# Twenty-eight modulation blocks moved from TensorE to VectorE in a two-layer diffusion-transformer kernel

## The chip, the cores and the metric

The kernel runs on one core of one Trainium2 chip. The metric is device time in microseconds, the median of three runs. Times in rows are counted from the start of the profiled span.

## The reference, cut to what matters

Two layers work on 256 latent and 256 context tokens of width 1024. Each layer draws six modulation vectors (shift, scale and gate for the mixer and for the feed-forward) from two condition vectors, one for the latent tokens and one for the context:

```
mod     = silu(c)     @ w_mod[l] + b_mod[l]      # 1024 x 6144 weights
mod_ctx = silu(c_ctx) @ w_mod[l] + b_mod[l]
x = x + g1 * mixer(rms_norm(x) * (1 + sc1) + sh1)
x = x + g2 * square(relu(modulate(x, sh2, sc2) @ w_ff1)) @ w_ff2
```

The context rows are updated in the first layer only. In layer 1 only shift and scale of the mixer's input are needed for them.

## The kernel before, in words

**Split products.** A dense product in float32 is made of three TensorE passes: every block of weights (1024 x 256, 1 MB) is split into a high part, which ScalarE copies out (L1381 in the feed-forward), and a low part, which VectorE subtracts (L1830). Both parts are written outside the ring, except for step 2, whose low part stays in its ring slot.

**The ring.** Blocks of weights come through a ring of three slots (`SLOTS = 3`). `weight_plan` lists them in order; block n takes the slot of block n - 3, and SyncE issues the loads in that order (L1199). Before each it waits until the block n - 3 is used up: a feed-forward block when its low half is split off, a modulation block when its product is done.

**The feed-forward of layer 0.** It has 32 steps (`FF_STEPS`), numbered f: steps 0 to 7 and 16 to 23 multiply by `w_ff1` (called ff1 steps here; two products of 24 matmuls), steps 8 to 15 and 24 to 31 by `w_ff2` (ff2 steps; one product of 48 matmuls). Steps 0 and 1 run together in `ff_first`; every later step has 48 matmuls of 512 columns (L1075 to L1077). The engines go through the steps in fixed order:

- ScalarE at step f: hidden block 2f (relu L1391, square L1395), high parts of step f + 2 (L1381, after TensorE has ended step f), hidden block 2f + 1.
- GpSimd squares each hidden block (L2444), and VectorE takes the low part from that (L1838).
- VectorE at step f: hidden block 2f, low parts of step f + 2 (L1830, two halves of 1024 columns), hidden block 2f + 1; in an ff2 step, in place of the hidden blocks, the residual (L2287).

**The modulation.** In the feed-forward of layer 0 the plan puts a modulation block behind nearly each step's block: four of layer 0 and 24 of layer 1 (`extra`; one step in seven from step 4 on goes without). TensorE multiplies it behind the step after, `modulation(key)`: eight matmuls with 32 columns of conditions as weights and 256 columns of `w_mod` moving (L586). For each pack of four or eight blocks (`PACKS`, `FF_PACKS`) ScalarE then copies the rows out of PSUM (L1328), TensorE turns them into columns (L605), and VectorE adds the bias (L1862). The last block stands behind step 31, and the last pack is turned in layer 1.

**The end of the layer.** SyncE issues the loads of layer 1's first three blocks, and behind the third, `("in", 1, "hq")`, the spill of the rows of X (L1231). VectorE's L1780 in the norm of layer 1 waits for the spill.

Of the kernel before, what the change touches and what calls it, by code (L numbers as in the profile page):

```python
# [74 lines left out]
def extra(l, stage, i):  # L75

    if l:
        return []
    if stage == "ff":
        j = i - 4 - (i - 4) // 7  # L80
# [6 lines left out]

IN_EXTRA = ("hq", "hv", "rq", "rk")

PACKS = [(0, 8, 4), (0, 12, 4), (0, 16, 4), (0, 20, 4), (1, 0, 8), (1, 8, 8), (1, 16, 8)]  # L90


def pack_of(key):
# [7 lines left out]
    l, b, n = pack  # L101
    return "mod", l, b + n - 1


FF_PACKS = {4: PACKS[3], 13: PACKS[4], 22: PACKS[5]}

FIRST = 4
FIRST_TILES = [(name, j) for name in ("hff", "hfb") for j in range(2)]
# [100 lines left out]
def build(nc, io, reached):  # L209

    with ExitStack() as ctx:
# [9 lines left out]
        whi = [sb(f"whi{i}", KD * 256, F32R)[:, :] for i in range(2)]  # L221
# [18 lines left out]
        lbt = sb("lbt", 16)  # L240
        small = sb("small", 256)
        sm = sb("sm", 64)

        with ExitStack() as shared:
            H, OUT, ACC, arena, X, ring = [shared.enter_context(nc.sbuf_tensor(name, [P, units * T], F32))
                                  for name, units in (("H", KD), ("OUT", 4), ("ACC", KD), ("arena", 45), ("X", KD),
                                                      ("ring", SLOTS * SLOT // T))]
        parts = ctx.enter_context(nc.sbuf_tensor("parts", [P, (3 * KD + 4 + 45 + SLOTS * SLOT // T) * T], F32R))
# [129 lines left out]
        s_atab = signal("mla_tables_loaded")  # L378
        s_row = signal("modulation_rows")
        s_mod = signal("modulation")  # L380
        s_sil = signal("conditions")
        s_sq = signal("squares")
        s_sum = signal("squares_summed")
# [44 lines left out]
        def sources(key):  # L428

            kind, l = key[0], key[1]  # L430
            if kind == "mod":
                return [(0, 2048, io["w_mod"][l, :, key[2] * 2048:(key[2] + 1) * 2048])]
# [56 lines left out]
        def _(pe):  # L489
# [610 lines left out]
            for l in range(DEPTH):  # L1100
# [13 lines left out]
                                modulation(key)  # L1114

                fill([("hq", 0), ("hq", 1)])
                if l:
                    modulation_columns(PACKS[6])
# [59 lines left out]
                for f in range(1, FF_STEPS):  # L1178
                    if f > 1:
                        ff_multiply(l, f)  # L1180
                    if f - 1 in FF_PACKS and l == 0:
                        modulation_columns(FF_PACKS[f - 1])
                    for key in extra(l, "ff", f - 1) if f else []:
                        modulation(key)


        @block.sync
        def _(sp):
            def load(n):
                key = plan[n]  # L1190
                if n >= SLOTS and blocks_last:

                    last = blocks_last[plan[n - SLOTS]]
                    before = plan[n - SLOTS]
                    user = s_wlo if before[0] in ("ff1", "ff2") and last[0] in range(DEPTH) else product
                    sp.wait_ge(*user.at(last))
                base = (n % SLOTS) * SLOT
                for a, b, src in sources(key):
                    sp.dma_start(ring[:, base + a:base + b], src).then_inc(loaded[n % SLOTS].sem, 16)  # L1199
# [7 lines left out]
            def load_first(i):  # L1207
                for x in range(2):
                    a = (i + FIRST * x) * 2048
                    sp.dma_start(unit(4 * (2 * i + x), 4), io["w_mod"][0, :, a:a + 2048]).then_inc(s_first[2 * i + x].sem, 16)  # L1210

            load_first(0)
            load(0)
# [6 lines left out]
            for n in range(3, len(plan)):  # L1220
                load(n)
                if plan[n][0] == "gate" and plan[n][2:] == (HG, 1):

                    l = plan[n][1]
                    sp.wait_ge(*product.at(("o", HG, l, 1)))
                    sp.wait_ge(*s_hd.at(("early", l, 256)))
                    sp.dma_start(RTAB, io["tables_rt"]).then_inc(s_rtab.sem, 16)
                if plan[n] == ("in", 1, "hq"):
                    for i, ks in enumerate((slice(0, 6), slice(6, KD))):
                        sp.wait_ge(*s_x.at(("x", 0, 1, ks.stop - 1)))  # L1230
                        sp.dma_start(io["spill"][:, ks], X[:, ks, 0:LAT]).then_inc(s_spill[i].sem, 16)  # L1231
# [18 lines left out]
        def _(act):  # L1250
# [62 lines left out]
            def first_rows(i):  # L1313
# [3 lines left out]
                if i >= 2:  # L1317
                    act.wait_ge(*product.at(("mcol", i - 2)))
                act.activation(SQ[:, 0, 256 * (i % 2):256 * (i % 2) + 256], ps[:, 0:256], ACT.Copy)\
                    .then_inc(*s_row.up(("row", i)))  # L1320

            def modulation_rows(pack):
# [331 lines left out]
            for l in range(DEPTH):  # L1654
# [3 lines left out]
                for name in ("hff", "hfb", "hq"):  # L1658
# [3 lines left out]
                        act.preload_act_table(ACT.Silu)  # L1662
                    if name == "hff":
                        part_high(l, ("in", "hv"))
                        if l:
                            modulation_rows(PACKS[6])
# [57 lines left out]
                for f in range(FF_STEPS):  # L1724
# [10 lines left out]
                    if f in FF_PACKS and l == 0:  # L1735
                        modulation_rows(FF_PACKS[f])


        @block.vector
        def _(dve):  # L1740
# [100 lines left out]
            def first_modulation(i):  # L1841
# [10 lines left out]
                                         in1=prm(0, "g1")[:, k].unsqueeze(2).broadcast_to([P, 2, 2]),  # L1852
                                         op0=ALU.add, op1=ALU.mult).then_inc(*s_mod.up(("coef", 0, 0, i)))
                dve.wait_ge(*s_mod.at(("coef", 0, 0, i)))

            def modulation(pack):

# [451 lines left out]
            for l in range(DEPTH):  # L2309
# [7 lines left out]
                part_low(l, ("in", "hv"))  # L2317
                if l:
                    hgrn_gates(l, "hfb", LATE, BW)
                    modulation(PACKS[6])  # L2320
                part_low(l, ("in", "hg"))
                for j in range(4):
                    evac(l, "hv", j)
# [78 lines left out]
                for f in range(FF_STEPS):  # L2402
# [7 lines left out]
                    else:  # L2410
# [10 lines left out]
                    if f - 1 in FF_PACKS and l == 0:  # L2421
                        modulation(FF_PACKS[f - 1])


        @block.gpsimd
# [210 lines left out]
```

## Time and profile before

| | |
|---|---|
| median of 3 runs | 1652.9 us (1651.52 to 1653.56) |
| span of the profiled execution | 1651.1 us |
| around the span, to the median | 1.8 us |
| TensorE, VectorE, ScalarE, GpSimd busy | 95%, 47%, 39%, 12% |
| feed-forward of layer 0, steps 2 to 31 | 684.4 to 1051.0 us |

The profiled execution's own time isn't listed beside its span, so the median of the three runs stands for it; the 1.8 us between them lie around the span. A row of a timeline has start, length, engine, line, operation, output and input, count (rows of one kind that follow each other are merged), and in brackets the idle time before it and what ended it.

### The profile page before, as it was taken

To read this page: it belongs to the slowest core of one execution; us is meant where nothing else is said; L and a number is where in the kernel's file an instruction comes from. 1 tells how busy PE (TensorE), PEld (TensorE's weight loads), DVE (VectorE), ACT (ScalarE), POOL (GpSimd) and SP (SyncE) were. 2 spreads that over 40 slices of the span, in tenths; PEclk is the share of its full clock that TensorE was granted. 3 is DMA by queue.
4 is the path that set the end of the run, shared out by engine and by line. 5 is a ranking of instruction groups with operands and counts; after the bars stand their busy time and mean duration, and the time that the engine had idled before them with its cause. 6 is when DMAs were issued, how large, how long until landed. Compare 5 with 4: busy or idle time off the path is not lost.

```text
span 1651.1 us, 24820 instructions
## 1 busy us (share of the span) xinstructions
PE 1575.7 (95%) x10540; PEld 1276.4 (77%) x10540; DVE 782.3 (47%) x1225; ACT 637.9 (39%) x959; POOL 201.6 (12%) x172
## 2 busy tenths in 40 slices
PE   5999999999999999899999999999999999999998
PEld 3888776765567777677777777688888768999998
DVE  4386236643633235532222323568367564565553
ACT  5623233262443233332113322452344555465452
POOL 0000002232001120121002200000004301112130
PEclk9999999999999999999999999999999999999999
DMA  8231323222131243254353534332231324455452
GB/s 355 103 105 53 134 90 115 76 76 91 37 115 58 90 160 117 84 196 190 133 198 129 193 139 180 101 128 80 84 144 60 119 94 147 141 187 197 179 182 100
DMA packets 36446, 212.83 MB, mean 129 GB/s; under 512 B 3888, under 2 KB 7344, under 8 KB 12656
## 3 DMA queue, kind: packets, MB, share of 16 engines
q1 hardware_dynamic: 36336, 211.24, 34.6%
q8 instruction: 84, 1.38, 0.3%
q14 instruction: 26, 0.21, 0.0%
HBM read 209.13 MB, written 2.10 MB: 128 GB/s over the span
## 4 chain that ended last, share of the span: by engine, by line
PE 88%; DVE 5%; DMA 3%; ACT 2%; issue 1%; SPq 0%; DVEq 0%; ACTq 0%
PE ps L1075 10%; PE ps L1076 10%; PE ps L1077 10%; PE ps L531 10%; PE ps L533 9%; PE ps L532 9%; PE ps L509 5%; PE ps L586 3%; PE ps L712 2%; PE ps L905 2%; PE ps L542 1%; DMA arena<-in_w_mod 1%; PE ps L543 1%; PE ps L544 1%; PE ps L1020 1%
## 5 line engine op out<-in xcount | busy, mean ns | idle before, releaser
L531 PE MATMUL ps<-parts,whi 128*128 128x512 f32 (+1 forms) x928 | 331.4, 357 | 13.2 <-issue 3.8
L533 PE MATMUL ps<-parts 128*128 128x512 f32 (+1 forms) x960 | 329.8, 343 | 0.0
L1077 PE MATMUL ps<-parts 128*128 128x512 f32 (+1 forms) x960 | 323.2, 337 | 0.0
L532 PE MATMUL ps<-parts,whi 128*128 128x512 f32 (+1 forms) x928 | 318.7, 343 | 0.0
L1075 PE MATMUL ps<-parts 128*128 128x512 f32 (+1 forms) x928 | 315.3, 340 | 0.0
L1076 PE MATMUL ps<-parts 128*128 128x512 f32 (+1 forms) x928 | 312.6, 337 | 0.0
L1830 DVE TENSOR_TENSOR parts<-ring,parts 128x1024 fp32r<-128x1024 f32 x124 | 147.6, 1232 | 248.8 <-ACT parts L1381 248.8
L1381 ACT ACTIVATE parts<-ring 128x1024 fp32r<-128x1024 f32 x124 | 124.4, 1050 | 266.1 <-PE ps L1077 254.6
L1804 DVE TENSOR_TENSOR parts<-ring,whi 128x1024 fp32r<-128x1024 f32 (+1 forms) x136 | 162.4, 1236 | 113.8 <-ACT whi L1340 113.7
L531 PEld LDWEIGHTS ps<-parts,whi 128*128 128x128 f32 x928 | 175.3, 189 | 49.1 <-issue 27.3
L533 PEld LDWEIGHTS ps<-parts 128*128 128x128 f32 x960 | 181.2, 189 | 23.1
L1075 PEld LDWEIGHTS ps<-parts 128*128 128x128 f32 x928 | 176.5, 190 | 28.6 <-issue 11.1
L1077 PEld LDWEIGHTS ps<-parts 128*128 128x128 f32 x960 | 182.5, 190 | 19.1
L532 PEld LDWEIGHTS ps<-parts,whi 128*128 128x128 f32 x928 | 175.4, 189 | 22.4 <-issue 1.4
L1076 PEld LDWEIGHTS ps<-parts 128*128 128x128 f32 x928 | 176.5, 190 | 17.4
L1340 ACT ACTIVATE whi<-ring 128x1024 fp32r<-128x1024 f32 (+1 forms) x136 | 134.8, 1043 | 80.6 <-DMA ring<-in_w_in 35.0
L2444 POOL TENSOR_TENSOR SG<-RS 128x512 f32<-128x512 f32 (+1 forms) x64 | 78.8, 1239 | 436.7 <-ACT RS L1391 436.5
L1493 ACT ACTIVATE SG<-ps 128x512 f32<-128x512 f32 (+1 forms) x64 | 31.1, 488 | 180.9 <-PE ps L533 180.8
L2454 POOL TENSOR_TENSOR arena<-arena,tb 128x512 f32<-128x512 f32 x24 | 27.7, 1168 | 595.2 <-ACT arena L1534 595.0
L509 PE MATMUL ps<-OUT,ring 128*128 128x512 f32 (+1 forms) x256 | 93.0, 485 | 1.0 <-DVE RS L2101 1.0
L2434 POOL TENSOR_TENSOR ACC<-ACC,SG 128x512 f32<-128x512 f32 (+1 forms) x48 | 52.2, 1089 | 334.0 <-DVE SG L2042 334.0
L2042 DVE SCALAR_TENSOR_TENSOR SG<-SG,ps 128x512 f32<-128x512 f32 (+1 forms) x48 | 26.5, 553 | 114.2 <-PE ps L509 110.5
(270 smaller groups left out, 1997.4 us busy)
## 6 DMA issues: line engine op xcount, KB each, us to landing
ring<-in_w_ff SPq DMA_DIRECT2D x64, 1024.0 KB, 4.6
ring<-in_w_in SPq DMA_DIRECT2D x60, 1024.0 KB, 4.9
ring<-in_w_mod SPq DMA_DIRECT2D x40, 1024.0 KB, 4.7
arena<-in_w_mod SPq DMA_DIRECT2D x8, 1024.0 KB, 21.0
ring<-in_w_branch SPq DMA_DIRECT2D x32, 256.0 KB, 5.2
ring<-in_w_out SPq DMA_DIRECT2D x8, 1024.0 KB, 4.9
arena<-in_tables_rt SPq DMA_DIRECT2D x2, 1280.0 KB, 7.6
X<-in_x SPq DMA_DIRECT2D x2, 1024.0 KB, 8.9
```

The lines of the kernel that those rows point to most:

```text
L509: last = pe.matmul(ps[0:m, 0:n], w[:, k, cols:cols + m], rhs[:, k, 0:n], start=(k == 0), stop=(k == kt - 1))
L531: pe.matmul(ps[0:m, 0:n], w_hi[:, k, c], x_hi[:, k, 0:n], start=(k == 0), stop=False)
L532: pe.matmul(ps[0:m, 0:n], w_hi[:, k, c], x_lo[:, k, 0:n], start=False, stop=False)
L533: last = pe.matmul(ps[0:m, 0:n], w_lo[:, k, c], x_hi[:, k, 0:n], start=False, stop=(k == KD - 1))
L1075: pe.matmul(ps[:, 0:nt], w_hi[:, k, c], x_hi[:, k, 0:nt], start=(k == 0), stop=False)
L1076: pe.matmul(ps[:, 0:nt], w_hi[:, k, c], x_lo[:, k, 0:nt], start=False, stop=False)
L1077: last = pe.matmul(ps[:, 0:nt], w_lo[:, k, c], x_hi[:, k, 0:nt], start=False, stop=(k == kt - 1))
L1340: act.activation(hi[:, h * x:h * (x + 1)], raw[:, h * x:h * (x + 1)], ACT.Copy)\
L1381: act.activation(ff_parts(l, f)[0][:, a], raw[:, a], ACT.Copy).then_inc(*s_whi.up((l, f, x)))
L1804: dve.tensor_tensor(lo[:, c], raw[:, c], hi[:, c], ALU.subtract).then_inc(*s_ml.up(("w", l, part, x)))
L1830: dve.tensor_tensor(lo[:, a], raw[:, a], hi[:, a], ALU.subtract).then_inc(*s_wlo.up((l, f, x)))
L2444: pool.tensor_tensor(SG[:, m % 3, 0:nt], r, r, ALU.mult).then_inc(*s_fp.up(("sq", l, m)))
```

## The change

The 28 blocks are computed by VectorE. The host lays their weights out by rows: partition p of a block holds two output columns of `w_mod`, each with its 1024 weights. Both condition vectors come as rows, repeated over the partitions, in `crow` (1 MB); ScalarE applies Silu to them at the end of step 0 (`condition_rows`). `dot` multiplies a row of weights by a row of conditions and sums in the same instruction (`accum_out`): four such instructions of 1024 elements for each of the first twelve blocks (two output columns, two conditions), two for each of the other sixteen, where only the latent condition is needed. VectorE issues them at the end of step f, behind the hidden blocks or the residual, for the block with number f - 1; all steps from 1 to 28 have one. A modulation block's slot is free once its last such instruction has ended (`s_dot`). The bias is added in `dot_sums`, four times in all. TensorE's part, the copy of the rows and the turning are gone for these blocks. The second buffer for high parts, `whi1`, shares its place with `crow`.

```
-        return [("mod", 0, 20 + i)] if i < 4 else [("mod", 1, j)] if (i - 4) % 7 != 6 else []
+        return [("mod",) + DOTS[i]] if i < len(DOTS) else []
...
+                    if before[0] == "mod" and before[1:] in DOTS:
+                        user = s_dot
...
+                if plan[n] == ff_block(0, 2):
+                    sp.wait_ge(*product.at(("wo", 0, KD - 1)))
+                    sp.dma_start(crow, io["c_rows"]).then_inc(s_crow.sem, 16)
...
+                act.wait_ge(s_crow.sem, 16)
+                act.activation(crow, crow, ACT.Silu).then_inc(*s_sil.up("rows"))
...
+                if (l, part) == (1, PARTED[1]):
+                    act.wait_ge(*s_dot.at(("mod",) + DOTS[-1]))
...
+                sides = dot_sides(l, b)
+                for j in range(2):
+                    for s in range(sides):
...
+                        last = dve.scalar_tensor_tensor(out=w[:, j, :] if s + 1 == sides else dotted,
+                                                        in0=w[:, j, :], scalar=1.0, in1=crow[:, s, :],
+                                                        op0=ALU.mult, op1=ALU.mult,
+                                                        accum_out=modv[:, l, 2 * b + j, s:s + 1])
...
+                last.then_inc(*s_dot.up(key))
...
-                    for key in extra(l, "ff", f - 1) if f else []:
-                        modulation(key)
...
-                    if f - 1 in FF_PACKS and l == 0:
-                        modulation(FF_PACKS[f - 1])
+                    for key in extra(l, "ff", f - 1) if f else []:
+                        dot(key)
```

## Rows read from the trace of the kernel before

**Rows 1.** The page: busy time by engine; the chain that ended last, by engine.
```profile
PE 1575.7 (95%) x10540; PEld 1276.4 (77%) x10540; DVE 782.3 (47%) x1225; ACT 637.9 (39%) x959; POOL 201.6 (12%) x172
...
PE 88%; DVE 5%; DMA 3%; ACT 2%; issue 1%; SPq 0%; DVEq 0%; ACTq 0%
```

**Rows 2.** Busy time by stretch: length, PE, PEld, DVE, ACT, POOL, clock, DMA share, GB/s.
```profile
684.40:1051.00 366.60, 361.82 (x1872) 281.95 (x1868) 113.37 (x134) 104.60 (x135) 44.37 (x32) 0.99 0.43 164
```

**Rows 3.** Timeline of ScalarE: high parts, each started by a step's end.
```profile
799.72 2.01 ACT L1381 ACTIVATE parts<-ring 128x1024 fp32r<-128x1024 f32 x2 [10.10 <-PE ps L1077]
811.83 2.01 ACT L1381 ACTIVATE parts<-ring 128x1024 fp32r<-128x1024 f32 x2 [10.11 <-PE ps L1077]
822.71 2.01 ACT L1381 ACTIVATE parts<-ring 128x1024 fp32r<-128x1024 f32 x2 [8.87 <-PE ps L1077]
```

**Rows 4.** Timeline of TensorE and of SyncE's queue behind step 2.
```profile
695.22 0.39 PE L1077 MATMUL ps<-parts 128*128 128x512 f32 x1
700.39 1.94 PE L586 MATMUL ps<-ring,wide 128*32 128x256 f32 x16 [4.78 <-DMA ring<-in_w_mod]
703.28 0.63 PE L1077 MATMUL ps<-parts 128*128 128x512 f32 x1
...
695.64 0.33 SPq L1199 DMA_DIRECT2D ring<-in_w_mod  x1
```

**Rows 5.** Timeline of ScalarE, VectorE and GpSimd in an ff1 step.
```profile
714.62 2.01 ACT L1381 ACTIVATE parts<-ring 128x1024 fp32r<-128x1024 f32 x2 [4.18 <-PE ps L1077]
716.53 0.57 ACT L1391 ACTIVATE RS<-ps 128x512 f32<-128x512 f32 x1
715.70 2.36 DVE L1830 TENSOR_TENSOR parts<-ring,parts 128x1024 fp32r<-128x1024 f32 x2 [4.02 <-ACT parts L1381]
719.07 0.69 DVE L1838 TENSOR_TENSOR parts<-SG,parts 128x512 fp32r<-128x512 f32 x1 [1.00 <-POOL SG L2444]
717.18 1.78 POOL L2444 TENSOR_TENSOR SG<-RS 128x512 f32<-128x512 f32 x1 [6.29 <-ACT RS L1391]
```

**Rows 6.** Timeline of VectorE in an ff2 step.
```profile
788.70 2.36 DVE L1830 TENSOR_TENSOR parts<-ring,parts 128x1024 fp32r<-128x1024 f32 x2 [8.96 <-ACT parts L1381]
790.98 0.87 DVE L2287 SCALAR_TENSOR_TENSOR X<-ps,modt,X 128x256 f32<-128x256 f32 x2
```

**Rows 7.** The page: DMA issues, count, size of one, us from issue to landing.
```profile
ring<-in_w_ff SPq DMA_DIRECT2D x64, 1024.0 KB, 4.6
```

**Rows 8.** Groups by line and shape: count, busy us, mean ns of one, idle before.
```profile
L1830 DVE TENSOR_TENSOR parts<-ring,parts 128x1024 fp32r<-128x1024 f32 x124 | 147.6, 1232 | 248.8 <-ACT parts L1381 248.8
L1633 ACT ACTIVATION_READ_ACCUMULATOR arena<-ps,sm 128x1 f32 x24 | 4.7, 194 | 0.0
L2273 DVE TENSOR_SCALAR sm<-sm 128x1 f32<-128x1 f32 x24 | 3.7, 154 | 0.8
```

**Rows 9.** Timeline of VectorE in the norm ahead of the feed-forward.
```profile
658.19 1.71 DVE L1761 SCALAR_TENSOR_TENSOR arena<-X,coef,RS 128x256 f32<-128x256 f32 x4
```

**Rows 10.** Timeline of VectorE and GpSimd at the first steps.
```profile
688.35 3.19 DVE L1830 TENSOR_TENSOR parts<-ring,parts 128x1024 fp32r<-128x1024 f32 x2
691.46 2.12 DVE L1838 TENSOR_TENSOR parts<-SG,parts 128x512 fp32r<-128x512 f32 x2
688.87 1.58 POOL L2444 TENSOR_TENSOR SG<-RS 128x512 f32<-128x512 f32 x1 [1.60 <-ACT RS L1391]
```

**Rows 11.** Timeline of ScalarE: a load of an activation table.
```profile
614.30 1.28 ACT L1272 ACT_TABLE_LOAD   x1
```

**Rows 12.** Timeline of TensorE, SyncE's queue and VectorE between the layers.
```profile
1051.03 1.07 PE L586 MATMUL ps<-ring,wide 128*32 128x256 f32 x16
1030.35 22.14 SPq L1199 DMA_DIRECT2D ring<-in_w_in  x3
1052.53 1.02 SPq L1231 DMA_DIRECT2D spilled_rows<-X  x2
1060.61 0.88 DVE L1780 SCALAR_TENSOR_TENSOR parts<-ACC,modt,parts 128x256 fp32r<-128x256 f32 x2 [3.94 <-DMA spilled_rows<-X]
```

More of the change, by code:

```diff
@@ L79, in extra @@
     if stage == "ff":
-        j = i - 4 - (i - 4) // 7
-        return [("mod", 0, 20 + i)] if i < 4 else [("mod", 1, j)] if (i - 4) % 7 != 6 else []
+        return [("mod",) + DOTS[i]] if i < len(DOTS) else []
     if stage == "in":
@@ L88, with dot_sides @@
 IN_EXTRA = ("hq", "hv", "rq", "rk")
-PACKS = [(0, 8, 4), (0, 12, 4), (0, 16, 4), (0, 20, 4), (1, 0, 8), (1, 8, 8), (1, 16, 8)]
+PACKS = [(0, 8, 4), (0, 12, 4), (0, 16, 4)]
+DOTS = [(0, b) for b in range(20, 24)] + [(1, b) for b in range(24)]
+SUMS = {(0, 23): (0, 20, 4), (1, 7): (1, 0, 8), (1, 15): (1, 8, 8), (1, 23): (1, 16, 8)}
+def dot_sides(l, b):
+    return 2 if l == 0 or b < 8 else 1
 def pack_of(key):
@@ L102, in pack_end @@
     return "mod", l, b + n - 1
-FF_PACKS = {4: PACKS[3], 13: PACKS[4], 22: PACKS[5]}
 FIRST = 4
@@ L219, in signal @@
             return signals[name]
-        whi = [sb(f"whi{i}", KD * 256, F32R)[:, :] for i in range(2)]
+        whi = [sb("whi0", KD * 256, F32R)[:, :]]
         tf = sb("tf", NTF)
@@ L242, in build @@
         sm = sb("sm", 64)
+        dotted = SQ.rearrange("p a t -> p (a t)")
         with ExitStack() as shared:
-            H, OUT, ACC, arena, X, ring = [shared.enter_context(nc.sbuf_tensor(name, [P, units * T], F32))
+            H, OUT, ACC, arena, X, ring, crow = [shared.enter_context(nc.sbuf_tensor(name, [P, units * T], F32))
                                   for name, units in (("H", KD), ("OUT", 4), ("ACC", KD), ("arena", 45), ("X", KD),
-                                                      ("ring", SLOTS * SLOT // T))]
-        parts = ctx.enter_context(nc.sbuf_tensor("parts", [P, (3 * KD + 4 + 45 + SLOTS * SLOT // T) * T], F32R))
+                                                      ("ring", SLOTS * SLOT // T), ("crow", 4))]
+        parts = ctx.enter_context(nc.sbuf_tensor("parts", [P, (3 * KD + 4 + 45 + SLOTS * SLOT // T + 4) * T], F32R))
+        whi.append(parts[:, 88 * T:92 * T])
+        crow = crow[:, :].rearrange("p (s k) -> p s k", s=2)
         X = X[:, :].rearrange("p (k t) -> p k t", k=KD)
@@ L380, in build @@
         s_mod = signal("modulation")
+        s_crow = signal("condition_rows_loaded")
+        s_dot = signal("modulation_products")
         s_sil = signal("conditions")
@@ L430, in sources @@
             kind, l = key[0], key[1]
+            if kind == "mod" and key[1:] in DOTS:
+                n = DOTS.index(key[1:])
+                return [(0, 2048, io["w_mod_rows"][:, n * 2048:(n + 1) * 2048])]
             if kind == "mod":
-                return [(0, 2048, io["w_mod"][l, :, key[2] * 2048:(key[2] + 1) * 2048])]
+                return [(0, 2048, io["w_mod"][:, key[2] * 2048:(key[2] + 1) * 2048])]
             if kind == "in":
@@ L1116, in _ @@
                 fill([("hq", 0), ("hq", 1)])
-                if l:
-                    modulation_columns(PACKS[6])
                 fill([("hv", j) for j in range(4)])
@@ L1209, in load_first @@
                     a = (i + FIRST * x) * 2048
-                    sp.dma_start(unit(4 * (2 * i + x), 4), io["w_mod"][0, :, a:a + 2048]).then_inc(s_first[2 * i + x].sem, 16)
+                    sp.dma_start(unit(4 * (2 * i + x), 4), io["w_mod"][:, a:a + 2048]).then_inc(s_first[2 * i + x].sem, 16)
             load_first(0)
@@ L1320, in first_rows, with condition_rows @@
                     .then_inc(*s_row.up(("row", i)))
+            def condition_rows():
+                act.wait_ge(s_crow.sem, 16)
+                act.activation(crow, crow, ACT.Silu).then_inc(*s_sil.up("rows"))
             def modulation_rows(pack):
@@ L1664, in _ @@
                         part_high(l, ("in", "hv"))
-                        if l:
-                            modulation_rows(PACKS[6])
                 part_high(l, ("in", "hg"))
@@ L1734, in _ @@
                         hidden(l, 2 * ff_block(l, f)[2] + 1)
-                    if f in FF_PACKS and l == 0:
-                        modulation_rows(FF_PACKS[f])
+                    if l == 0 and f == 0:
+                        condition_rows()
         @block.vector
@@ L1854, in first_modulation, with dot @@
                 dve.wait_ge(*s_mod.at(("coef", 0, 0, i)))
+            def dot(key):
+                _, l, b = key
+                if (l, b) == DOTS[0]:
+                    dve.wait_ge(*s_sil.at("rows"))
+                w = weights(dve, key)[:, 0:2048].rearrange("p (j k) -> p j k", j=2)
+                sides = dot_sides(l, b)
+                for j in range(2):
+                    for s in range(sides):
+                        if s + 1 < sides and (l, b, j) != DOTS[0] + (0,):
+                            dve.wait_ge(*s_dot.at(("scratch", l, b, 0) if j else
+                                                  ("scratch",) + DOTS[DOTS.index((l, b)) - 1] + (1,)))
+                        last = dve.scalar_tensor_tensor(out=w[:, j, :] if s + 1 == sides else dotted,
+                                                        in0=w[:, j, :], scalar=1.0, in1=crow[:, s, :],
+                                                        op0=ALU.mult, op1=ALU.mult,
+                                                        accum_out=modv[:, l, 2 * b + j, s:s + 1])
+                        if s + 1 < sides:
+                            last.then_inc(*s_dot.up(("scratch", l, b, j)))
+                last.then_inc(*s_dot.up(key))
+                new_last[key] = key
+                if (l, b) in SUMS:
+                    dot_sums(*SUMS[l, b])
@@ new lines, in dot_sums @@
+            def dot_sums(l, b, n):
+                sides = dot_sides(l, b)
+                dve.wait_ge(*s_dot.at(("mod", l, b + n - 1)))
+                m = slice(2 * b, 2 * b + 2 * n)
+                dve.tensor_tensor(modv[:, l, m, 0:sides], modv[:, l, m, 0:sides],
+                                  prm(l, "bmod")[:, m].unsqueeze(2).broadcast_to([P, 2 * n, sides]), ALU.add)\
+                    .then_inc(*s_mod.up(("sum", l, b)))
+                dve.wait_ge(*s_mod.at(("sum", l, b)))
+                for w, scale in ((0, 4), (1, 16)):
+                    if l and b <= scale < b + n:
+                        dve.scalar_tensor_tensor(out=coefv[:, l, w, :, 0:sides],
+                                                 in0=modv[:, l, 24 * w + 8:24 * w + 16, 0:sides], scalar=1.0,
+                                                 in1=prm(l, ("g1", "g2")[w]).unsqueeze(2).broadcast_to([P, KD, sides]),
+                                                 op0=ALU.add, op1=ALU.mult).then_inc(*s_mod.up(("coef", l, w)))
+                        dve.wait_ge(*s_mod.at(("coef", l, w)))
@@ L2319, in _ @@
                     hgrn_gates(l, "hfb", LATE, BW)
-                    modulation(PACKS[6])
                 part_low(l, ("in", "hg"))
@@ L2420, in _ @@
                             sum_square(l + 1, 0, b - 1)
-                    if f - 1 in FF_PACKS and l == 0:
-                        modulation(FF_PACKS[f - 1])
+                    for key in extra(l, "ff", f - 1) if f else []:
+                        dot(key)
         @block.gpsimd
@@ L2605 @@
         "params": params,
-        "w_mod": layers(lambda l: blocks(w_mod[l], KD, even(6 * D))),
+        "w_mod": np.ascontiguousarray(blocks(np.asarray(w_mod[0])[:, 0:20 * 256], KD, even(20 * 256))),
+        "w_mod_rows": np.ascontiguousarray(np.concatenate(
+            [np.asarray(w_mod[l])[:, b * 256:(b + 1) * 256].T.reshape(2, P, D).transpose(1, 0, 2).reshape(P, -1)
+             for l, b in DOTS], 1)),
+        "c_rows": np.ascontiguousarray(np.tile(np.stack([np.asarray(c)[0], np.asarray(c_ctx)])[None], (P, 1, 1))),
         "w_in": layers(lambda l: blocks(w_in[l], KD, spans)),
```

1 line of the change is left out of this document (removed).

## The prediction

> **What bounds the kernel now.** The page comes first: TensorE is busy 95% of the span and makes up 88% of the chain that ended last [rows 1]. Such a share is a mean, so the next view is the stretch that the change touches, steps 2 to 31 of layer 0's feed-forward: TensorE busy 361.8 of 366.6 us at a granted clock of 0.99, VectorE only 113.4 [rows 2]. At first sight TensorE has work to give away and VectorE has 253 us of room. But room over a stretch says nothing of order: what matters is what waits for the work that moves. So I read the timelines for how long a step is, and then who releases the loads.
>
> High parts start at the end of a step, so their spacing is the step: 12.11 us with a modulation block, 10.88 without [rows 3]. A block costs TensorE 1.23 us. One place costs more: behind step 2 TensorE stands from 695.45 (the row at 695.22 and 0.23 us, the 48th part of a step) to 700.39 for a modulation block issued at 695.64, and then pays a slower clock: the block takes 1.94 us where 1.07 is usual [rows 4, 12], and the matmuls after it last 0.63 where 0.39 is usual, the lower of the clock's two levels, for some 2 us [rows 4].
>
> **What the change removes.** 28 blocks leave TensorE. The one behind step 2 takes its 4.9 us of waiting and about 2.1 us of slow clock (0.9 in the block, about 1.2 in the matmuls behind it) with it. The other 26 that stand between steps give 26 x 1.23 = 32.0 us, the one of step 2 another 1.2. The last stands behind step 31, at 1051.03 [rows 12], and belongs to the gap between the layers. If nothing else took the time's place, the stretch would be 32.0 + 1.2 + 4.9 + 2.1 = 40 us shorter.
>
> Between the layers more goes. Before, the load of "hq" took the slot of that last block, so SyncE was through with it only at 1052.49 (1030.35 + 22.14) and came to the spill behind it at 1052.53; VectorE then waits 3.94 us for the spill [rows 12]. After, the plan ends with two feed-forward blocks, "hq" takes the slot of step 31, which is free over 10 us ahead of the end, and the larger part of the spill can go once its rows are there. I take 3.9 us, and 0.7 for the block itself, the norm's sums standing behind it: 4.6. Turning the packs and copying their rows (TensorE, ScalarE) is a few tenths each beside other work: nothing.
>
> **What a product costs VectorE.** The trace has no instruction of VectorE that sums as it writes. The nearest, with two inputs in SBUF and 1024 columns, lasts 1.23 us [rows 8], and two in a row 2.36, so one follows the other after 1.14 [rows 5]. On ScalarE the sum is read out by a second instruction of 0.19 us; a VectorE instruction on one column lasts 0.15 [rows 8]. Instructions overlap, so I add 0.11: 1.25 us per product. Bounds: 1.14 (the read-out is hidden) and 1.42 (1.23 + 0.19, nothing overlaps). A block is 4 x 1.25 = 5.0 us for the first twelve, 2.5 for the other sixteen; in all 80 x 1.25 = 100 us, which VectorE has.
>
> The page Vector Engine (DVE) Microarchitecture Reference of the Trainium skill says under "Points that are easy to get wrong" that this form of instruction with two SBUF sources wider than bf16 runs at half rate, as no read port is left for the accumulator. It is a rival below. The trace speaks against it for the plain form: four of 256 columns, both sources float32 in SBUF, take 1.71 us [rows 9], 0.43 each, where at 1.04 ns a column half rate would need 0.53 each and 2.1 in all. With the sum no row shows it.
>
> **What waits for it: a loop through the ring.** This decides. The plan alternates step block, modulation block, so in a ring of three the block of step f + 3 takes the slot of modulation block f - 1. Before, TensorE gave that slot back right behind step f. Now VectorE does, and its products stand at the end of its queue for step f, behind hidden block 2f + 1. That hidden block in turn stands on ScalarE behind the high parts of step f + 2, which need their load, and that load took a slot which the products one step earlier gave back. So each turn holds, in series:
> - the load, 4.65 us (median 4.6 [rows 7]; the one issued at 695.64 was used at 700.39, 4.75 [rows 4]; bounds 4.4 and 4.9);
> - from its landing to the end of the hidden block, ff1 step: high parts begin at 714.62, low part of the hidden block ends at 719.07 + 0.69 = 719.76, so 5.14 us [rows 5]. In an ff2 step: low parts begin 1.08 later [rows 5] and the residual 2.28 after that [rows 6], 3.36, then 0.87 for the residual: 4.23;
> - the products.
>
> In ff1 steps there is a collision as well: GpSimd's square of the other hidden block falls into the products. At 688.35 two VectorE instructions that last 2.36 alone took 3.19 with such a square under way [rows 10]: 0.83 us. Bounds: nothing, if the square finds a gap, and 0.83. I take it whole, since the products leave no gap.
>
> One turn, which sets the step:
> - A, ff1, four products: 4.65 + 5.14 + 5.0 + 0.83 = 15.62
> - B, ff2, four: 4.65 + 4.23 + 5.0 = 13.88
> - C, ff2, two: 4.65 + 4.23 + 2.5 = 11.38
> - D, ff1, two: 4.65 + 5.14 + 2.5 + 0.83 = 13.12
>
> All are longer than TensorE's 10.88, and three of the four longer than the 12.11 of before. So TensorE waits for weights.
>
> **The sum over the stretch.** Step 3's block is loaded already, so step 3 follows step 2 at once, which ends a block's 1.2 us earlier than before, at 694.3. On ScalarE the Silu of the condition rows delays the first steps by a table load, 1.28 [rows 11], and 2.0 for 2048 columns (as two of 1024 [rows 5]). Before, hidden block 3 ended at 691.46 + 0.69 [rows 10]; most of the 3.3 passes on, and I put the first products at 694.5. They end at 699.5, the load lands at 704.2, the first half of the low parts is there 1.08 + 1.15 later: step 4 starts at 706.4. Then the starts follow the loop, counted by the step whose load was released: steps 5 to 10 by A, 6 x 15.62 = 93.7 (800.1); 11 to 15 by B, 69.4 (869.5); 16 to 18 by C, 34.1 (903.6); 19 to 25 by D, 91.8 (995.4). Step 24 needs the last hidden block: landing of block 25 at 993.1, + 5.14 + 0.7 for its last matmuls = 999.0. From there TensorE is the slower one: 7 x 10.88 = 76.2, and 0.6 for two steps whose loop is slightly behind: the end at 1075.8, where it was at 1050.9 (just ahead of the row at 1051.03 [rows 12]). That is 24.9 later; less 4.6 between the layers: +20.3. The span becomes 1671.4, and with the 1.8 us around it, as for the median of the runs, the time is 1673.2.
>
> The rest is covered. The load of the condition rows (1 MB) is issued at the end of the mixer and used at the end of step 0, with the whole norm in between, which is under way at 658.19 [rows 9], 26 us ahead of step 2; without that cover it would add 4.65 once. SyncE's wait ahead of it holds back nothing, as the load before it needs the same slot event. ScalarE's wait for the last products ahead of "hfb" is met some 15 us early. `dot_sums` is four short pairs, under 0.5 us each. A pause of TensorE costs clock, as behind step 2, up to about 2.1 us; in A, B and D the step has 2.2 us or more of slack for it, in C 0.5, so up to 3 x 2.1 = 6 for the upper end.
>
> **The range of the likeliest case.** Products at 1.14: 11 turns x 4 x 0.11 + 10 x 2 x 0.11 + 4 x 0.11 = 7.5 less; at 1.42, 0.17 more each, 11.6 more. No collisions: 13 x 0.83 = 10.8 less. Load 4.4 or 4.9: 21 x 0.25 = 5.3 either way. Slow clock: +6. All low 1649.6, all high 1696.1; likely 1655 to 1696.
>
> **Rivals.**
> - Half rate for the products: + 1.07 us each (1024 columns at 1.04 ns), so 11 x 4.28 + 10 x 2.14 + 4.3 at the start = 73, and steps 26 to 29 stay in the loop at 13.5, + 10: 1673 + 83 = 1756. It decides if a product lasts over 2 us. Against it stands the row of plain ones [rows 9]; for it, that a sum needs another path. 0.10. This is what the skill's rule would give.
> - The other side, by the loop's length: products at 1.14, no collision, loads at 4.4 bring it to 1650; from there each 0.1 us less per load takes another 2.1 off, so 1645 with loads at 4.15. It decides from the point where A is near 14.1. For it: GpSimd's square can often run before the products start. 0.12, of which half is faster.
> - The full gain: the loads keep ahead, steps at 10.88: 1652.9 - 40 - 4.6 = 1608. It needs a loop under 10.88, so products under 0.3 us, or a slot that isn't waited for; the order in the queues speaks against it. It is also the plain reading of the busy shares. 0.05.
> - The forecast, a loop as above: 0.73.
>
> **How the numbers follow.** About 0.2% (3.3 us) is what a measurement of this kernel can tell from no change. Faster: 0.05 + 0.06 = 0.11; the same: 0.05, from the rest of the second rival; slower: 0.84. The range 1648 to 1700 leaves out the first and third rival and the low tail of the second, about 0.2.
>
> **What would show it.** Right: high parts in the feed-forward of layer 0 start on a load (before, on a matmul's end), about 15.6 us apart in steps 4 to 8, 14 in 10 to 14, 11 to 13 later; a load is issued within 0.1 us of the end of a block's last product; TensorE idles 3 to 5 us a step in the first half; no wait for the spill. The products' rows give 1.25 us apart. Wrong: TensorE stays gapless in those steps, or loads are issued well ahead of the products' end; then the loop isn't closed, and the gain stands.

## The result, and the profile after

The changed kernel takes 1675.95 us (median of 4 runs, 1673.0 to 1677.51), the kernel before 1652.21 beside it (1650.88 to 1653.56): a ratio of 1.0138, 95% interval 1.0121 to 1.0155. It is slower by 23.7 us, where 20.3 were predicted. Engines' totals and the chain of the page, against [rows 1]:

```profile
PE 1563.2 (93%) x10076; PEld 1276.8 (76%) x10076; DVE 880.6 (53%) x1385; ACT 637.9 (38%) x957; POOL 201.7 (12%) x172
...
PE 70%; issue 14%; DVE 7%; ACT 4%; DMA 3%; POOL 2%; SPq 0%; DVEq 0%; ACTq 0%; POOLq 0%
```

TensorE has less to do, and its share of the chain falls from 88% to 70%: what came in is VectorE, ScalarE, GpSimd and "issue", time in which an engine waited for nothing that the profile shows; the share of loads stays at 3%. The stretch of steps 2 to 31 by itself, from 684.4 to its new end, against [rows 2]:

```profile
core 0: us, PE busy (x) PEld busy (x) DVE busy (x) ACT busy (x) POOL busy (x), PEclk, DMA share, GB/s
684.40:1075.00 390.60, 346.88 (x1435) 279.05 (x1434) 211.90 (x296) 104.71 (x133) 44.21 (x31) 0.95 0.42 158
```

It lasts 390.6 us in place of 366.6. TensorE is busy 14.9 us less and idle 38.9 us more (43.7 against 4.8). By the prediction's count the blocks that left took 33.2 us of TensorE's time in this stretch, and 2.1 us of slow clock went with them; so some 20 us of the busy time that is left, an estimate, is what the lower level of the clock adds (granted 0.95, where it was 0.99). VectorE is busy 54% of the stretch, so it isn't full. The waits, summed, say who is late:

```profile
ACT parts L1400 <- DMA ring<-in_w_ff: 239.3, 26, 11.8
...
PE ps L1088 <- DVE parts L1847: 27.6, 17, 4.3
```

High parts wait 26 times for a load of feed-forward weights, where such a wait stood once before, and TensorE waits 17 times for low parts. One ff1 step of the new loop in the timelines of ScalarE, VectorE, GpSimd and SyncE, against [rows 3, 5]:

```profile
719.93 2.00 ACT L1400 ACTIVATE parts<-ring 128x1024 fp32r<-128x1024 f32 x2 [10.99 <-PE ps L1090]
722.50 2.78 POOL L2500 TENSOR_TENSOR SG<-RS 128x512 f32<-128x512 f32 x2 [12.51 <-ACT RS L1410]
724.38 1.44 DVE L1855 TENSOR_TENSOR parts<-SG,parts 128x512 fp32r<-128x512 f32 x1 [1.00 <-POOL SG L2500]
725.75 1.21 DVE L1885 SCALAR_TENSOR_TENSOR SQ<-ring,crow 128x1024 f32<-128x1024 f32 x1
726.89 0.08 DVE L1885 DVE_READ_ACCUMULATOR SQ<-ring,crow 128x1 f32 x1
...
729.18 1.22 DVE L1885 SCALAR_TENSOR_TENSOR ring<-ring,crow 128x1024 f32<-128x1024 f32 x1
730.33 0.08 DVE L1885 DVE_READ_ACCUMULATOR ring<-ring,crow 128x1 f32 x1
730.43 0.33 SPq L1208 DMA_DIRECT2D ring<-in_w_ff  x1
730.81 0.43 SPq L1208 DMA_DIRECT2D ring<-in_w_mod_rows  x1
735.39 2.00 ACT L1400 ACTIVATE parts<-ring 128x1024 fp32r<-128x1024 f32 x2 [11.16 <-DMA ring<-in_w_ff]
739.84 1.44 DVE L1855 TENSOR_TENSOR parts<-SG,parts 128x512 fp32r<-128x512 f32 x1 [1.00 <-POOL SG L2500]
```

Read it as a circle. High parts start at 719.93 (the row names TensorE as the last releaser; their load, issued at 715.15, was due at the same time); the low part of the hidden block is out of the way at 725.75; four products run back to back until 730.41; SyncE issues the load at 730.43, and it is used at 735.39, where the next turn begins: 5.82 + 4.66 + 4.98 = 15.46 us. TensorE hangs behind it. After the 4.30 us that it stands ahead of 737.85 its matmuls run at the lower level of its clock (0.63 each), after 2.52 us ahead of 722.39 at the higher one (0.39 in the rows that follow):

```profile
722.39 0.47 PE L1088 MATMUL ps<-parts 128*128 128x512 f32 x1 [2.52 <-DVE parts L1847]
...
737.85 0.69 PE L1088 MATMUL ps<-parts 128*128 128x512 f32 x1 [4.30 <-DVE parts L1847]
738.34 0.63 PE L1089 MATMUL ps<-parts 128*128 128x512 f32 x1
```

The same circle in an ff2 step of layer 0, against [rows 6]:

```profile
809.86 2.01 ACT L1400 ACTIVATE parts<-ring 128x1024 fp32r<-128x1024 f32 x2 [11.78 <-DMA ring<-in_w_ff]
...
813.23 0.87 DVE L2344 SCALAR_TENSOR_TENSOR X<-ps,modt,X 128x256 f32<-128x256 f32 x2
814.01 1.21 DVE L1885 SCALAR_TENSOR_TENSOR SQ<-ring,crow 128x1024 f32<-128x1024 f32 x1
...
818.59 0.08 DVE L1885 DVE_READ_ACCUMULATOR ring<-ring,crow 128x1 f32 x1
818.70 0.33 SPq L1208 DMA_DIRECT2D ring<-in_w_ff  x1
...
823.60 1.06 ACT L1400 ACTIVATE parts<-ring 128x1024 fp32r<-128x1024 f32 x1 [11.74 <-DMA ring<-in_w_ff]
```

4.15 + 4.66 + 4.93 = 13.74 us, and no wait for GpSimd in it. Between the layers the spill now goes early, and the norm passes its place without a wait, against [rows 12]:

```profile
1060.66 15.93 SPq L1243 DMA_DIRECT2D spilled_rows<-X  x2
1080.00 0.87 DVE L1797 SCALAR_TENSOR_TENSOR parts<-ACC,modt,parts 128x256 fp32r<-128x256 f32 x2
1080.09 0.77 PE L655 MATMUL ps<-parts,whi 128*128 128x512 f32 x1 [2.65 <-ACT parts L1318]
```

### The profile page after: what moved, and what is told of

It is laid out like the page before. It is cut to its first block, busy times and chain, and to the rows that moved or that the text cites. A ratio compares the mean times of both kernels' runs of the same rounds, so it can differ in the third digit from the quotient of the medians.

```text
span 1673.9 us, 24051 instructions
## 1 busy us (share of the span) xinstructions
PE 1563.2 (93%) x10076; PEld 1276.8 (76%) x10076; DVE 880.6 (53%) x1385; ACT 637.9 (38%) x957; POOL 201.7 (12%) x172
## 3 DMA queue, kind: packets, MB, share of 16 engines
q8 instruction: 80, 1.31, 0.3%
## 4 chain that ended last, share of the span: by engine, by line
PE 70%; issue 14%; DVE 7%; ACT 4%; DMA 3%; POOL 2%; SPq 0%; DVEq 0%; ACTq 0%; POOLq 0%
PE ps L544 10%; PE ps L546 9%; PE ps L545 9%; PE ps L522 5%; PE ps L1088 5%; PE ps L1089 5%; PE ps L1090 5%; DMA ring<-in_w_ff 2%; PE ps L725 2%; PE ps L918 2%; POOL SG L2500 2%; PE ps L555 1%; PE ps L556 1%; PE ps L557 1%; PE ps L655 1%
## 5 line engine op out<-in xcount | busy, mean ns | idle before, releaser
L1088 PE MATMUL ps<-parts 128*128 128x512 f32 (+1 forms) x928 | 320.6, 345 | 43.7 <-DVE parts L1847 27.6
L546 PE MATMUL ps<-parts 128*128 128x512 f32 (+1 forms) x960 | 330.4, 344 | 0.0
L1090 PE MATMUL ps<-parts 128*128 128x512 f32 (+1 forms) x960 | 328.7, 342 | 0.0
L1089 PE MATMUL ps<-parts 128*128 128x512 f32 (+1 forms) x928 | 318.6, 343 | 0.0
L1847 DVE TENSOR_TENSOR parts<-ring,parts 128x1024 fp32r<-128x1024 f32 x124 | 146.8, 1225 | 218.6 <-ACT parts L1400 218.6
L1088 PEld LDWEIGHTS ps<-parts 128*128 128x128 f32 x928 | 179.9, 194 | 71.0 <-issue 41.2
L1090 PEld LDWEIGHTS ps<-parts 128*128 128x128 f32 x960 | 186.3, 194 | 20.6
L546 PEld LDWEIGHTS ps<-parts 128*128 128x128 f32 x960 | 182.2, 190 | 22.9
L544 PE MATMUL ps<-parts 128*128 128x512 f32 (+1 forms) x544 | 193.7, 356 | 3.5 <-issue 1.7
L1089 PEld LDWEIGHTS ps<-parts 128*128 128x128 f32 x928 | 180.3, 194 | 18.9
L545 PE MATMUL ps<-parts 128*128 128x512 f32 (+1 forms) x544 | 186.8, 343 | 0.0
L544 PE MATMUL ps<-parts,whi 128*128 128x512 f32 (+2 forms) x416 | 149.6, 360 | 9.7 <-DVE SG L2099 3.4
L545 PE MATMUL ps<-parts,whi 128*128 128x512 f32 (+2 forms) x416 | 143.5, 345 | 0.0
L1821 DVE TENSOR_TENSOR parts<-ring,parts 128x1024 fp32r<-128x1024 f32 x72 | 85.6, 1230 | 75.1 <-ACT parts L1359 75.0
L544 PEld LDWEIGHTS ps<-parts 128*128 128x128 f32 x544 | 103.3, 190 | 23.9 <-issue 11.6
L545 PEld LDWEIGHTS ps<-parts 128*128 128x128 f32 x544 | 103.4, 190 | 12.2 <-issue 0.7
L1821 DVE TENSOR_TENSOR parts<-ring,whi 128x1024 fp32r<-128x1024 f32 (+1 forms) x68 | 81.5, 1239 | 42.1 <-ACT whi L1359 42.1
L544 PEld LDWEIGHTS ps<-parts,whi 128*128 128x128 f32 (+1 forms) x416 | 79.0, 190 | 26.2 <-issue 16.1
## 6 DMA issues: line engine op xcount, KB each, us to landing
arena<-in_w_mod SPq DMA_DIRECT2D x8, 1024.0 KB, 20.3
```

The source lines that it names most:

```text
L544: pe.matmul(ps[0:m, 0:n], w_hi[:, k, c], x_hi[:, k, 0:n], start=(k == 0), stop=False)
L545: pe.matmul(ps[0:m, 0:n], w_hi[:, k, c], x_lo[:, k, 0:n], start=False, stop=False)
L546: last = pe.matmul(ps[0:m, 0:n], w_lo[:, k, c], x_hi[:, k, 0:n], start=False, stop=(k == KD - 1))
L1088: pe.matmul(ps[:, 0:nt], w_hi[:, k, c], x_hi[:, k, 0:nt], start=(k == 0), stop=False)
L1089: pe.matmul(ps[:, 0:nt], w_hi[:, k, c], x_lo[:, k, 0:nt], start=False, stop=False)
L1090: last = pe.matmul(ps[:, 0:nt], w_lo[:, k, c], x_hi[:, k, 0:nt], start=False, stop=(k == kt - 1))
```

## The experiments

The theory is the prediction's: products at the end of VectorE's queue close a loop through the ring (1). Its rivals: VectorE has too much to do wherever the products stand (2), or TensorE is slowed by the memory traffic or its clock (3).

**Products at the head of the queue.** Each block's products are issued before the other work of the next step; nothing else changes.

```
                     kind, _, b, *half = ff_block(l, f)
+                    for key in extra(l, "ff", f - 1) if f else []:
+                        dot(key)
...
-                    for key in extra(l, "ff", f - 1) if f else []:
-                        dot(key)
```

> The same instructions; only the products of the block with number f - 1 stand at the head of VectorE's queue for step f, ahead of hidden block 2f, where they stood at its end. Theory 1 (the loop through the ring): the slot is given back one step earlier than its load is needed, so the loop spans two steps, about 4.85 + 5.15 + 4.6 = 14.6 us for two, and no longer binds; TensorE is gapless at 10.9 us a step, the stretch from step 2 to 31 takes about 328 us in place of 392, the time is 1608 to 1618 us. High parts start on a matmul's end again. Theory 2 (VectorE itself is what the steps are long by: 100 us more work of its own): its work is unchanged, so the time stays within 5 us of 1676. Theory 3 (VectorE's products slow TensorE's matmuls or its clock as they read the same memory): the same, 1676, with matmuls further apart than 0.227 us while products run.

Measured: 1614.03 us (1611.4 to 1618.0), ratio to the kernel before 0.977, interval 0.9745 to 0.9796. This beats both kernels, and is close to the 1608 of the prediction's full gain. Its timeline:

```profile
723.06 0.08 DVE L1885 DVE_READ_ACCUMULATOR ring<-ring,crow 128x1 f32 x1
...
723.16 0.33 SPq L1208 DMA_DIRECT2D ring<-in_w_ff  x1
...
731.89 2.01 ACT L1400 ACTIVATE parts<-ring 128x1024 fp32r<-128x1024 f32 x2 [4.17 <-PE ps L1090]
...
742.77 2.01 ACT L1400 ACTIVATE parts<-ring 128x1024 fp32r<-128x1024 f32 x2 [4.17 <-PE ps L1090]
```

The load still goes out right behind the last product, but 8.7 us ahead of its use (723.16 to 731.89). High parts wait for TensorE again, and are 10.88 us apart, TensorE's own step. VectorE does the same 28 blocks in less time, so (2) falls; the bytes are the same in a shorter time, so (3) falls too. GpSimd's squares still run into the products (those that write the ring last 1.38 on average, 1.22 in the changed kernel); that costs nothing now, as no one waits for their end. Of the 64.6 us between the two spans 60.6 lie in the stretch and 4.0 behind it.

**Products behind the low parts**, ahead of the second hidden block or the residual.

```
                         split_low(l, f + 2)
+                    for key in extra(l, "ff", f - 1) if f else []:
+                        dot(key)
...
-                    for key in extra(l, "ff", f - 1) if f else []:
-                        dot(key)
```

> The same instructions; the products stand between the low parts of step f + 2 and hidden block 2f + 1 (or the residual). Theory 1: the loop stays within a step but loses its way through the hidden block or the residual: load 4.85 + high and low parts 3.45 + products 4.6 = 12.9 us for blocks of four products, 10.6 for blocks of two, which is under TensorE's 10.88. Eleven steps of 12.9 (up to 0.75 more where GpSimd's square gets in between), the others 10.9: 1674 - 11 x 2 - 7 x 2.2 - 4 = 1633 us, 1628 to 1645. Theories 2 and 3: no change, 1671 to 1681.

Measured: 1661.23 us (1660.78 to 1663.16), ratio 1.0051, interval 1.0034 to 1.0069. The gain over the changed kernel is 15 us, where 43 were expected, and the expected range of 1628 to 1645 was missed. The ff2 turns came out as expected, 13.0 and 10.6 us; the ff1 turns did not, 14.65 and 12.3. VectorE and GpSimd in one of these:

```profile
721.53 2.06 DVE L1885 SCALAR_TENSOR_TENSOR SQ<-ring,crow 128x1024 f32<-128x1024 f32 x1
...
723.53 2.05 DVE L1885 SCALAR_TENSOR_TENSOR ring<-ring,crow 128x1024 f32<-128x1024 f32 x1
...
720.73 3.76 POOL L2500 TENSOR_TENSOR SG<-RS 128x512 f32<-128x512 f32 x2 [10.88 <-ACT RS L1410]
```

Now both squares of the step fall on products, which take 2.06 and 2.05 us instead of 1.21: 1.7 us per turn in place of the 0.75 that one square takes in the changed kernel.

**The products for the context cut short.** In the first twelve blocks, two of the four products.

```
+                        c = slice(0, D) if s + 1 == sides else slice(0, 64)
-                        last = dve.scalar_tensor_tensor(out=w[:, j, :] if s + 1 == sides else dotted,
-                                                        in0=w[:, j, :], scalar=1.0, in1=crow[:, s, :],
+                        last = dve.scalar_tensor_tensor(out=w[:, j, :] if s + 1 == sides else dotted[:, c],
+                                                        in0=w[:, j, :] if s + 1 == sides else crow[:, 1, c], scalar=1.0, in1=crow[:, s, c],
```

> Places as in the changed kernel, but of the 24 products for the context's condition in the first twelve blocks only 64 of 1024 columns are computed, and those on other data; the context's modulation is left out thereby. Theory 1: a turn with four products loses 2 x 1.0 = 2.0 to 2.1 us, so steps go from 15.4 to 13.3 (ff1) and from 13.7 to 11.7 (ff2), the rest is as it was: 11 x 2.05 + 2 = 24 us less, 1650 to 1655. Theory 2, VectorE's own busy time sets the length: 24 x 1.0 = 24 us less as well, so this run prices the slope and does not tell the two apart; spread over all its waits it would be less. Theory 3: TensorE disturbed for 24 us less, 1 to 5 us less in time.

Measured: 1651.09 us (1646.71 to 1653.89), ratio 0.9991, interval 0.9979 to 1.0004: 25 us back, where 24 were expected. Turns of 15.3 become 13.3 to 13.6, those of 13.7 become 11.7. Two starts of high parts in such an ff1 turn, 13.31 us apart:

```profile
717.60 2.00 ACT L1400 ACTIVATE parts<-ring 128x1024 fp32r<-128x1024 f32 x2 [9.13 <-DMA ring<-in_w_ff]
730.91 2.00 ACT L1400 ACTIVATE parts<-ring 128x1024 fp32r<-128x1024 f32 x2 [9.00 <-DMA ring<-in_w_ff]
```

In the stretch, time comes back with the length of the products, step by step, in the turns that are shortened; the others keep their 11.5 and 13.1. Of the 25.5 us between the spans that is 21.9; the other 3.6 stand behind the stretch, as told below, and that the total is so near to 24 is in part luck.

**The spill ahead of "hq" in the kernel before.** The prediction's term between the layers by itself: the spill is issued before the load of "hq" and not behind it.

```
+                if plan[n] == ("in", 1, "hq"):
+                    for i, ks in enumerate((slice(0, 6), slice(6, KD))):
+                        sp.wait_ge(*s_x.at(("x", 0, 1, ks.stop - 1)))
+                        sp.dma_start(io["spill"][:, ks], X[:, ks, 0:LAT]).then_inc(s_spill[i].sem, 16)
...
-                if plan[n] == ("in", 1, "hq"):
-                    for i, ks in enumerate((slice(0, 6), slice(6, KD))):
-                        sp.wait_ge(*s_x.at(("x", 0, 1, ks.stop - 1)))
-                        sp.dma_start(io["spill"][:, ks], X[:, ks, 0:LAT]).then_inc(s_spill[i].sem, 16)
```

> The kernel before with one change: SyncE issues the two spills ahead of the load of hq of layer 1, not behind it. VectorE's wait of 3.94 us for the spill goes or shrinks to under 0.5. If that wait is worth its length, as the prediction had it, the time is 3.5 to 4 us less: 1648 to 1649. If TensorE makes most of it up, because its matmuls ran at the lower clock beside the wait, 1 to 1.5 us less: 1651.

Measured: 1649.44 us (1646.9 to 1652.01), ratio 0.9976, interval 0.9965 to 0.9986: 2.9 us less by the medians than the kernel before beside it (2.3 to 5.8 by the interval). The median lies between the two expectations, and the interval leaves the first of them open. The wait is gone from VectorE's timeline. How much TensorE had stood for it is in the profile before, in the group of its matmuls there (busy, mean; idle and what ended it):

```profile
L649 PE MATMUL ps<-parts,whi 128*128 128x512 f32 x64 | 17.6, 396 | 1.4 <-DVE parts L1780 1.4
```

**GpSimd's squares cut short**, in the changed kernel and in the one with the products behind the low parts. The same edit in both:

```
-                pool.tensor_tensor(SG[:, m % 3, 0:nt], r, r, ALU.mult).then_inc(*s_fp.up(("sq", l, m)))
+                c = slice(0, nt if l else 64)
+                pool.tensor_tensor(SG[:, m % 3, c], r[:, c], r[:, c], ALU.mult).then_inc(*s_fp.up(("sq", l, m)))
```

> The changed kernel with GpSimd's square of the hidden rows cut to 64 of 512 columns in layer 0 (the other columns of the square keep old values, so the low parts of the hidden rows there are not the reference's). In the trace of the changed kernel VectorE waits 1.00 us for the square in every ff1 step, and the low part behind it takes 1.44 us instead of 0.69, both ahead of the products. Theory 1 (the turn of the ring is a loop of waits in which those 1.75 us stand): six turns of 15.3 us become about 13.6 us, seven of 13.1 us about 11.4 us, the ff2 turns stay at 13.7 and 11.45; 13 x 1.75 = 23 us less, 1653 us (1650 to 1658). Theory 2 (only the collision of the two engines counts, the wait moves elsewhere): 13 x 0.75 = 10 us less, 1666 us. Theory 3 (VectorE's or GpSimd's squares stand outside the loop): 1676 us.

Measured: 1653.64 us (1650.8 to 1655.83), ratio 1.0001, interval 0.9991 to 1.0012: 22 us less than the changed kernel, near the 23 of theory 1. By turns it is 14.06 for 15.3 and 11.7 for 13.1, so 1.2 to 1.4 less and not 1.75:

```profile
732.29 1.98 POOL L2501 TENSOR_TENSOR SG<-RS 128x64 f32<-128x64 f32 x2 [12.13 <-ACT RS L1410]
...
733.43 0.69 DVE L1855 TENSOR_TENSOR parts<-SG,parts 128x512 fp32r<-128x512 f32 x1 [0.25 <-ACT RS L1410]
734.04 1.31 DVE L1885 SCALAR_TENSOR_TENSOR SQ<-ring,crow 128x1024 f32<-128x1024 f32 x1
```

The hidden block's low part is back at 0.69, but VectorE still waits 0.25 for ScalarE, and a product takes 0.10 more beside the second, short square. In the spans, which differ by 25.2 us (1673.9 and 1648.7), the thirteen turns give 17.1 and the one behind them 1.0; the first load goes out earlier as well (its high parts start at 701.54 and not at 704.65), which gives 3.1; 4.0 come after the stretch and are told of below. So the mechanism is that of theory 1, with less per turn, and the total meets it in part by luck.

> The products between the low parts and the second hidden block, as in the run that gave 1661 us, with GpSimd's square cut to 64 of 512 columns in layer 0 (the rest of the square keeps old values). Theory 1 (there the first two products took 2.05 us instead of 1.21 because GpSimd's two squares ran beside them): all products 1.15 us apart; five ff1 turns of 14.65 us become 13.0, as the ff2 turns are, and seven of 12.3 us fall to TensorE's own 10.88 us: about 8 + 10 = 18 us less, 1643 us (1638 to 1649). Theory 2 (the products are slow there because they run while the next blocks land in the ring, whatever GpSimd does): the first two products stay at 2.05 us, 1661 us.

Measured: 1633.67 us (1632.79 to 1640.15), ratio 0.989, interval 0.9868 to 0.9912. Theory 1 holds, with 9 us more than it gave; the time lies below its range of 1638 to 1649. The products' rows:

```profile
731.15 1.31 DVE L1885 SCALAR_TENSOR_TENSOR SQ<-ring,crow 128x1024 f32<-128x1024 f32 x1
...
732.39 1.30 DVE L1885 SCALAR_TENSOR_TENSOR ring<-ring,crow 128x1024 f32<-128x1024 f32 x1
```

2.06 became 1.31: it was the squares. The ff1 turns are 13.1 with four products and 10.8 with two, and the stretch ends 23.4 us earlier than with whole squares (1037.84 against 1061.21). The five and the seven turns that I had counted gave some 18 us of that, as expected; the rest stands in the first turn and in those where one kind of turn follows another. Another 2.9 us of the span come after the stretch.

## Why the prediction was right

The sign, the mechanism and the end of the stretch were right. The stretch ends at 1075.1, predicted 1075.8.

| | predicted | measured |
|---|---|---|
| first products of step 2 | 694.5 | 695.12 |
| turns A, B, C, D | 15.62, 13.88, 11.38, 13.12 | 15.3 to 15.5, 13.7, 11.45, 13.1 |
| a product, start to start | 1.25 | 1.146 |
| issue of a load to its use | 4.65 | 4.85 to 4.96 |
| landing to end of the hidden block, with the collision (ff1) | 5.97 | 5.82 |
| landing to end of the residual (ff2) | 4.23 | 4.15 |
| between the layers and after | -4.6 | -1.4 |

**A product.** It came out at the lower bound: the read-out of the sum is an instruction of its own, 0.08 us, and the next product starts with it. Four products take 4.66 us in the turn, 0.34 less than I had them; the load is 0.2 to 0.31 dearer, and the way to the end of the hidden block 0.15 shorter. The errors offset each other, so that the turns are nearer than their terms is luck.

**The load.** Why it is longer stays open. In the changed kernel one of modulation weights is issued 0.38 us behind each (rows at 730.43 and 730.81), and that isn't the reason: in the run with the products at the head of the queue it follows 3 to 4 us later, and those of feed-forward weights take 4.8 us in the median all the same. Only the modulation loads themselves fall, from 6.9 in the changed kernel to 4.8:

```profile
ring<-in_w_ff SPq DMA_DIRECT2D x64, 1024.0 KB, 4.8
...
ring<-in_w_mod_rows SPq DMA_DIRECT2D x28, 1024.0 KB, 4.8
```

In the feed-forward of layer 1, where no modulation load stands in the queue, it is 4.8 in the changed kernel too, against 4.6 before.

**The collision.** It was there, at 0.75 us, but not on the products: the square of the second hidden block falls on VectorE's low part of the first (1.44 for 0.69). Either way it stands in the loop. Ahead of it lies the 1.00 us that VectorE waits for the first square, which I had inside the 5.14 without naming it. The cut squares show that together they are worth 1.2 to 1.4 us of the ff1 turn.

**Half rate.** The rival fell in the first products. The Trainium skill's page Vector Engine (DVE) Microarchitecture Reference says, under "Points that are easy to get wrong", that this form halves its rate with two SBUF sources that aren't bf16. The trace differs: 1024 float32 columns with the sum, both sources in SBUF, follow each other after 1.146 us, as two plain instructions did in [rows 5].

**Between the layers: the term that was mis-sized.** "I take 3.9 us" took VectorE's wait for TensorE's, which was 1.4; by the rows below the wait is worth 1.75. Of the span's +22.8 us the stretch has 24.2 (1050.9 to 1075.1); the gap behind it is 0.8 shorter, as predicted; and from there to the end only 0.6 was won. For each run, from the first product of layer 1 on, in one execution each (executions of one kernel lie 2 to 10 us apart in all):

| | from there to the end, us | TensorE's clock in its first 30 us | wait for the spill |
|---|---|---|---|
| before | 594.4 | 0.95 | yes |
| after | 593.8 | 0.90 | no |
| products behind the low parts | 592.5 | 0.95 | no |
| spill ahead of "hq" | 590.8 | 0.95 | no |
| context products short | 590.2 | 1.00 | no |
| products at the head | 589.8 | 1.00 | no |
| squares short, both kernels | 589.8, 589.6 | 1.00 | no |

The totals hold more than the wait, as the clock falls in other places too. So compare the way to the same matmul, the first of 256 columns behind that first product; here it is before, after, in the run with the products behind the low parts, and with the spill ahead of "hq":

```profile
1081.67 0.28 PE L531 MATMUL ps<-parts 128*128 128x256 f32 x1
```

```profile
1104.79 0.28 PE L544 MATMUL ps<-parts 128*128 128x256 f32 x1
```

```profile
1089.44 0.28 PE L544 MATMUL ps<-parts 128*128 128x256 f32 x1
```

```profile
1078.88 0.28 PE L531 MATMUL ps<-parts 128*128 128x256 f32 x1
```

From the first product (1056.67, 1080.09, 1066.18 and 1055.63) that is 25.00, 24.70, 23.26 and 23.25 us. The two runs without the wait at the clock of before, 0.95, agree: the wait is worth 1.75 us. The changed kernel has this gain and loses 1.44 of it again to a lower clock, 0.90: 1.75 less 1.44 is 0.3 at this place. The 3.6 us that the run with the spill ahead gains to the end hold another 1.5 that is clock and not the wait's length: 60 to 75 us behind the first product the granted clock is 0.89 before and 1.00 there, after a pause of 2.22 us in both. Windows of 30 us of after and of the run with the products at the head:

```profile
1080.09:1110.09 30.00, 30.00 (x141) 25.45 (x142) 16.72 (x38) 14.68 (x26) 0.00 (x0) 0.90 0.16 57
```

```profile
1019.53:1049.53 30.00, 28.80 (x152) 24.84 (x153) 19.47 (x41) 17.41 (x30) 0.00 (x0) 1.00 0.23 78
```

In both TensorE has stood 2.65 us just before; in the first it then runs on the lower level of 1.2 GHz until 1085.8, in the second on the higher one at once. Why the same pause costs clock in one and not in the other wasn't tried. In the runs with a clock of 1.00 here the gain after the stretch is 4.2 to 4.8 us beside the 0.8 of the gap; that this is near the 4.6 predicted is luck, as most of it is clock.

The sum, then: +24.9 predicted and +24.2 measured for the stretch, -4.6 and -1.4 behind it, +20.3 and +22.8 in the span. Up to the first ff2 step TensorE stands 2.3 to 4.3 us before a step, and in that step another 6.0 for the last hidden block, a wait that I had in step 24 alone; in the ff2 steps behind it stands 0.2 to 2.6. I gave 3 to 5 for all of them.

## What to carry to other kernels

Work moved to an engine with room is paid for where it stands in that engine's queue: if its end gives back a buffer, add up the circle from that release over the load to the work that must end first, and compare it with the step. Here one position in the queue is worth 62 us, from 1676 to 1614, with the same instructions, all but some 4 of them in the stretch. Put the work that frees a buffer ahead of the work that needs the next one, and look for the engines that share time with it only inside that circle.

## What was not expected of the hardware

**VectorE and GpSimd take turns.** A GpSimd square of 512 float32 columns takes 1.04 us while VectorE is idle (a row of the kernel before), one of 64 columns 0.29 (a row of the last run):

```profile
721.96 1.04 POOL L2444 TENSOR_TENSOR SG<-RS 128x512 f32<-128x512 f32 x1 [2.99 <-ACT RS L1391]
```

```profile
688.01 0.29 POOL L2501 TENSOR_TENSOR SG<-RS 128x64 f32<-128x64 f32 x1 [4.06 <-ACT RS L1410]
```

A square that starts while VectorE's second low half runs, as in [rows 5], takes 1.78, and the two low halves take no longer than without a square: 2.36 in [rows 5] and in [rows 6]. In the other order VectorE pays: an instruction with two SBUF inputs that comes while a square is under way takes 0.75 to 0.85 us longer (0.85 the product at 721.53, 0.84 the one at 723.53, 0.75 a low part), and 0.10 with 64 columns. From 64 to 512 columns the square alone grows by 0.75 us and the highest price by as much, some 1.7 ns a column in both. So whichever comes second waits, and what it costs VectorE is the square's own length but for about 0.2 us. The 1.00 us in the ff1 turn is of this kind too: 0.74 of it is the square standing behind VectorE's low half. The Trainium skill's page SBUF — State Buffer, section "Terms", says that VectorE and GpSimd share a pair of ports, which one of them holds for its full instruction while the other stands. These rows agree with that but for the 0.2 us.

**The read-out of a sum costs next to nothing.** The row of 0.08 us starts where the next product starts, and products follow each other after 1.146 us, where two plain instructions did after 1.14 [rows 5].
